# Two staging buffers for the data transforms, transfers spread over a period, and weights loaded a stage earlier, in an eight-core hybrid encoder block

**Trace summary.** The page is one execution under the profiler, slowest core; times in us unless marked ns, Lnnn a source line. Parts: engine busy times, 40 slices in busy tenths (PEclk is TensorE's granted clock), DMA queues, the critical chain, the costliest instruction groups (busy, mean ns, idle before and its releaser), DMA issues. The chain is left out here.

```text
span 862.0 us, 13809 instructions; the slowest of 8 cores (851.5 to 862.0 us)
## 1 busy us (share of the span) xinstructions
PE 714.9 (83%) x5782; PEld 573.7 (67%) x5782; DVE 436.9 (51%) x502; ACT 304.4 (35%) x375; POOL 139.4 (16%) x201
## 2 busy tenths in 40 slices
PE   2779999999999899998749997887868798754566
PEld 1669889899999899887516666554646465524454
DVE  3934456744537998256513422436444556433473
ACT  5722232323425556045412343332424243202141
POOL 4030000000000000000003313343524343001000
PEclk9579999999999999999957998898979899977698
DMA  7742122133451446259481316488474948642070
GB/s 222 243 123 72 52 77 94 51 135 107 136 172 50 147 148 195 97 160 279 135 221 42 122 50 166 112 190 195 101 194 109 221 107 201 201 109 73 20 261 24
DMA packets 63999, 116.68 MB, mean 135 GB/s; under 512 B 5410, under 2 KB 39426, under 8 KB 63042
## 3 DMA queue, kind: packets, MB, share of 16 engines
q1 hardware_dynamic: 55138, 90.59, 36.6%
q0 software_dynamic: 8800, 25.22, 10.7%
HBM read 77.51 MB, written 6.82 MB: 98 GB/s over the span
## 5 line engine op out<-in xcount | busy, mean ns | idle before, releaser
L121 DVE TENSOR_TENSOR win_split<-win_raw,win_split 128x2048 fp32r<-128x2048 f32 x40 | 91.3, 2289 | 51.3 <-ACT win_split L117 51.3
L1414 DVE TENSOR_TENSOR products<-psum,spectra 128x1024 f32<-128x1024 f32 x48 | 58.6, 1220 | 71.0 <-PE psum L1199 70.9
L117 ACT ACTIVATE win_split<-win_raw 128x2048 fp32r<-128x2048 f32 x40 | 76.2, 1911 | 44.8 <-PE psum L624 25.5
L343 PE MATMUL psum<-xa_high,win_split 128*128 128x512 f32 x192 | 78.5, 409 | 2.9 <-PEq L156 2.9
L1046 POOL TENSOR_TENSOR filter_folded<-filter_taps 128x512 f32<-128x512 f32 x48 | 60.3, 1277 | 81.4 <-DVE filter_taps L1393 41.5
L600 PE MATMUL psum<-xe_high,win_split 128*128 128x128 f32 (+2 forms) x320 | 60.9, 286 | 3.5 <-DVE win_split L121 3.5
L600 PEld LDWEIGHTS psum<-xe_high,win_split 128*128 128x128 f32 x320 | 51.6, 196 | 4.3 <-DVE win_split L121 4.1
L345 PE MATMUL psum<-xa_high,win_split 128*128 128x256 f32 x192 | 54.3, 283 | 0.0
L347 PE MATMUL psum<-xb_high,win_split 128*128 128x256 f32 x192 | 54.3, 283 | 0.0
L1393 DVE TENSOR_TENSOR filter_taps<-psum,decay_chunk 128x1024 f32<-128x1024 f32 x24 | 29.4, 1224 | 48.0 <-PE psum L1124 28.5
L1124 PE MATMUL psum<-w_all,h_t 64*128 64x256 f32 x192 | 34.9, 454 | 20.6 <-ACT stage_data L1320 16.5
(11 more groups left out here) (211 smaller groups left out, 1649.1 us busy)
## 6 DMA issues: line engine op xcount, KB each, us to landing
win_raw<-in_w_in SPq DMA_DIRECT2D x40, 1024.0 KB, 6.0
decay_chunk<-in_decay SPq DMA_DIRECT2D x6, 1024.0 KB, 11.3
filter_mid<-stage_filter SPq DMA_DIRECT2D x24, 256.0 KB, 8.8
filter_mid<-stage_filter POOLq DMA_DIRECT2D x24, 256.0 KB, 7.9
x_tok<-in_x_nat SPq DMA_DIRECT2D x8, 512.0 KB, 8.4
wout_raw<-in_w_out SPq DMA_DIRECT2D x4, 1024.0 KB, 13.7
v_tok_d<-z_tok POOLq DMA_DIRECT2D x6, 512.0 KB, 3.1
x_tok_d<-z_tok POOLq DMA_DIRECT2D x6, 512.0 KB, 3.1
```

The costliest lines, as they stand in the source:

```text
L117: act.activation(self.slot(u)[:, 0, :], self.raw[u % self.n_raw][:], ACT.Copy).then_inc(self.high_done, 1)
L121: dve.tensor_tensor(self.slot(u)[:, 1, :], self.raw[u % self.n_raw][:], self.slot(u)[:, 0, :].bitcast(F32), ALU.subtract).then_inc(self.lo ...
L343: pe.matmul(ps[:, 2 * (n % 2), :], w, xa[xp][:, k, 0:512], start=begin, stop=end)
L1414: dve.tensor_tensor(prod.rearrange("p (x k) n -> p x k n", x=2), ps[:, 4 + g % 2, :].rearrange("p (x n) -> p x n", x=2).unsqueeze(2).to_br ...
```

**Timings so far.**

- median of two timed runs: 878.15 us (876.38 and 879.91)
- the profiled execution's own time: 863.79 us
- its span on core 1, the slowest: 862.0 us
- spans of the eight cores: 851.5 to 862.0 us
- mean granted TensorE clock, core 1: 0.908 of full

**Computes.**

```python
proj = rmsnorm(x) @ w_in + b_in                       # 1024 tokens x 1024 channels in
v, x1, x2 = split(short_conv(proj[:, :2304]))         # 768 channels each
k = rfft(filters of length 2048, from a small MLP)    # h = sin(...) @ w4 times a decay, orders 0 and 1
y = x1 * irfft(rfft(v, 2048) * k[:, 0])
y = x2 * irfft(rfft(y, 2048) * k[:, 1])               # skip terms sit in tap 0 of the filters
o = dilated banded attention, 8 heads x 3 groups, ALiBi, q/k normalised
u_h = (y * silu(gate_h)) @ w_hy_out;  u_a = (o * silu(gate_a)) @ w_at_out
out = x + (sigmoid(mg_h) * u_h + sigmoid(mg_a) * u_a) @ w_out
```

**Modification.**

1. **Weights a stage earlier.** `w4z`, `dist` and `w4` are loaded at the end of `own_inputs` by SyncE (`load_early`), into the raw panel buffers, each as its last panel is split. `w4z` has its own semaphore `zero_in`. `zero(0)` now comes ahead of `score(0)`. The VectorE addition of the zero taps, one of 1x768 per order, becomes three of 1x256, laid on three partitions. `v` of chunk 0 is loaded once `zero` is ready, as it lies over `w4z`.
2. **Decay in four parts**, 256 KB each, with a semaphore each: parts 0 and 1 of chunk c+1 are issued at `taps(c, 1)`, parts 2 and 3 at `spectrum(c, 0)`.
3. **Two staging buffers**, one for each order. ScalarE's `first` waits for the transfers of the same order one chunk earlier.
4. **x1 and v in the quiet part**: `x1` of c+1 and `v` of c+3 are issued at `second(c, 1, 1)`, behind the transfers of `inverse(b, 1)`.
5. **Memory moved** so that `p_t` lies over `ybuf`, not over `data_mid_a`; the wait for all heads goes away, and `first(0, 0, *)` stands after `weigh(2)`.
6. **Order.** In the attention steps the spectra of chunk 0 come later, and `taps(2, 0)` moves to the lead. `out` is cut in two: its VectorE part (`gate`) ends the attention steps, its TensorE part follows `second(0, 0, 1)`. In the lead, `first(1, 0, *)` comes before `inverse(0, 0)`, and two spectra come before `inverse(0, 1)`.
7. **In a period**, `own_last(c-1)` comes before `filter(f, 0)`, not after; `filter(f, 2)` before `second(b, 0, 0)`, and `filter(f, 3)` before `second(b, 0, 1)`.

```diff
-    def load_first(self, eng):
+    def load_early(self, eng, panels):
+        last = len(panels.sources)
+        eng.wait_ge(panels.low_done, last - 2)
+        eng.dma_start(self.w4z[0:HD], self.io["w4_zero"]).then_inc(self.zero_in, 16)
+        eng.dma_start(self.w4z[HD:HD + 1], self.io["hy_skip"].rearrange("a o c -> a (o c)")).then_inc(self.zero_in, 16)
+        eng.wait_ge(panels.low_done, last - 1)
         eng.dma_start(self.dist[:], self.io["alibi"]).then_inc(self.dist_in, 16)
+        eng.wait_ge(panels.low_done, last)
         for d in range(2):
             eng.dma_start(self.w4[64 * d:64 * d + HD], self.io["hf_w4"].rearrange("k (o d c) -> k d o c", o=2, d=2)[:, d]).then_inc(self.w4_in, 16)
-        self.load_dec(eng, 0)
+
+    def load_first(self, eng, zero_ready):
+        self.load_dec(eng, 0, 0)
+        self.load_dec(eng, 0, 1)
         eng.dma_start(self.dft[:], self.io["dft"]).then_inc(self.dft_in, 16)
-        self.load_v(eng, 0)
+        self.load_dec(eng, 0, 2)
+        self.load_dec(eng, 0, 3)
...
+        eng.wait_ge(zero_ready, 2 * ZERO_PARTS)
+        self.load_v(eng, 0)
...
     step("second", 0, 0, 0)
     step("second", 0, 0, 1)
-    step("taps", 2, 1)
+    step("out")
+    step("first", 1, 0, 0)
+    step("first", 1, 0, 1)
+    step("taps", 2, 0)
     step("inverse", 0, 0)
     step("second", 0, 0, 2)
     step("second", 0, 0, 3)
-    step("first", 1, 0, 0)
-    step("first", 1, 0, 1)
+    step("taps", 2, 1)
+    step("spectrum", 1, 0)
+    step("spectrum", 1, 1)
     step("inverse", 0, 1)
...
+    of(c - 1, "own_last")
     of(f, "filter", 0)
-    of(c - 1, "own_last")
     of(f, "taps", 2)
...
     of(c, "first", 1, 1)
+    of(f, "filter", 2)
     of(b, "second", 0, 0)
-    of(f, "filter", 2)
+    of(f, "filter", 3)
     of(b, "second", 0, 1)
-    of(f, "filter", 3)
     of(f, "first", 0, 0)
...
-                def last(c, n):
                     if n == 1 and c + 1 < CHUNKS:
-                        sync.wait_ge(r_used, 2 * c + 2)
-                        mix.load_x1(sync, c + 1)
+                        sync.wait_ge(taps_ready, 4 * c + 2)
+                        mix.load_dec(sync, c + 1, 0)
+                        mix.load_dec(sync, c + 1, 1)
+
+                def second(c, o, g):
+
+                    if o == 1 and g == 1:
+                        if c + 1 < CHUNKS:
+                            sync.wait_ge(r_used, 2 * c + 2)
+                            mix.load_x1(sync, c + 1)
+                        if c + 3 < CHUNKS:
+                            sync.wait_ge(d_full, nth["first", c + 2, 0, 1])
+                            mix.load_v(sync, c + 3)
...
                     act.wait_ge(d_full, at)
-                    if at > 2:
-                        for j in range(4 * n, 4 * n + 4):
-                            act.wait_ge(sent_d[j], 16 * ((at - 1) // 2))
-                    act.activation(stage_d[:, 4 * n:4 * n + 4].rearrange("p j h c -> p h j c"),
+                    if c:
+                        for odd in range(2):
+                            act.wait_ge(sent_d[o][n][odd], 32 * c)
+                    act.activation(stages[o][:, 4 * n:4 * n + 4].rearrange("p j h c -> p h j c"),
```

More of the change, by code:

```diff
@@ L815, in attention_steps @@
     step("weigh", 4)
+    step("filter", 1, 0)
+    step("score", 7)
+    step("taps", 1, 2)
+    step("turn", 6)
     step("filter", 1, 1)
-    step("score", 7)
+    step("weigh", 5)
     step("taps", 1, 3)
-    step("turn", 6)
-    step("first", 0, 0, 0)
-    step("weigh", 5)
-    step("first", 0, 0, 1)
     step("turn", 7)
@@ L825, in attention_steps @@
     step("weigh", 6)
+    step("filter", 1, 3)
     step("weigh", 7)
-    step("filter", 1, 3)
-    step("taps", 2, 0)
-    step("out")
+    step("gate")
 def lead_steps(step):
@@ L1031, in spectrum @@
                             panels.load(sync, u)
-                do = dict(score=score, taps=taps, last=last, first=first, inverse=inverse, filter=filter, spectrum=spectrum)
-                mix.load_first(sync)
+                do = dict(gate=gate, taps=taps, second=second, first=first, inverse=inverse, filter=filter, spectrum=spectrum)
+                mix.load_first(sync, zero_ready)
                 all_steps(lambda name, *a: do[name](*a) if name in do else None)
@@ L1448, in own_last @@
                         panels.low(dve, 0)
-                do = dict(score=score, turn=turn, out=out, zero=zero_taps, taps=taps, second=second, last=last_product, own_last=own_last)
+                do = dict(score=score, turn=turn, gate=gate, out=out, zero=zero_taps, taps=taps, second=second, last=last_product, own_last=own_last)
                 all_steps(lambda name, *a: do[name](*a) if name in do else None)
@@ L1572, in program @@
         after_gates = own.at
-        keep["at_gate"] = own.take("attention_gate", [P, 512])
         keep["k_t"] = own.take("keys_t", [P, PAIRS, N_KEYS])
@@ L1585, in program @@
         attend_and_mix(nc, ps, keep, Arena(nc, after_gates, end), mix, panels)
-        merge(nc, ps, keep, panels, last, io, out)
+        merge(nc, ps, keep, panels, last, io, out, stored)
 def transform_tables():
```

149 lines of the change are left out of this document (81 added, 68 removed).

**Effect.** Run time went down by 4.9%.

The changed kernel takes 828.14 us (median of 11 runs, 824.61 to 840.21), against 874.38 (866.42 to 897.65, 10 runs) for the kernel before on the same chip. The ratio is 0.9509, 95% interval 0.9464 to 0.9555: 4.9% faster. In some executions the cores of one die run at a lower clock and the time is some per cent longer; the medians in this document include such executions and the ratios do not, so a ratio is not the quotient of its two medians. The time is the forecast's number, but not by the forecast's account, and that the two agree to a microsecond is luck. On the profiled execution I had predicted 814.1 and it took 819.98, a gain of 43.8 us where 49.7 were forecast; the missing 5.9 us were made up because the median stands 1.010 times above this profile (828.14 / 819.98), not 1.0166 times. As a ratio the forecast was 0.943 (828 / 878.15), outside the interval measured.

A forecast was written before the change was run, and what follows sets the result against it. TensorE sets the time, interrupted by waits followed by half-rate work. Start 10.8, lead 9.7, periods 0 to 4 4.9, 10.6, 7.2, 3.0, 3.5: together 49.7; 863.8 - 49.7 = 814.1, times 1.0166 = 828 us, range 806 to 848.

The forecast's parts named there:

- Start: Start of the attention steps: early weights remove waits, 10.3 us, plus 2 for clock, minus 1.5 for bias row: 10.8 us.
- Lead: End of the attention steps and lead: new order covers waits, 5.7 us, plus 4 of clock loss: 9.7 us.
- With the second buffer ScalarE waits for transfers one chunk old: the waits of TensorE go.: Periods 0 to 2: TensorE's waits of 4.62, 7.62 and 4.26 us go, with 2.3 us a period of half-rate work.
- rival A: The wait moves to `second(c, 1, 0)`, 2.5 us in each of periods 0 to 3; 838 us, chance 0.17.
- Landing of `data_mid_b`: Ahead of `second(c, 1, 0)`: without `x1`, landing comes at 12.0 us, just in time; 0.3 us a period charged.
- Decay, "nobody waits for it": Decay loads in quarters: nothing in the sum hangs on them; smaller transfers cost an estimated 2 us of DMA time a period.
- Period 0: Gain 4.62 + 2.3 - 2.0 for late `back`, 4.9 us; sign: a 3 to 4 us wait before `last(0, 0)`.
- Own rows and filter move: In a period: `own_last` ahead of `filter(f, 0)` saves 0.95 us in periods 1 to 3; moving `filter(f, 2)` gives nothing.
- Period 4: The 9.49 us wait behind output weights and `x1` shrinks as `x1` goes: 3.5 us gained.
- B: The DMA engines become the bound of a period; four periods 4 us longer, 844 us, chance 0.13.
- C: The staging buffer is not what holds TensorE; only start and lead gain, 20.5 us: 857 us, chance 0.04.
- D: Attention steps: the clock does not come back, 0.92 us per us of full-rate work; 880 us and above, chance 0.03.

The follow-up runs named there:

- e11: The changed kernel with `weigh(0)` ahead of `taps(0, 2)` in the attention steps; 826.20 us, ratio to before 0.950.
- e7: The changed kernel with four spectra instead of two ahead of `inverse(0, 1)` in the lead; 827.28 us, ratio to before 0.951.
- e2: The changed kernel with both buffers, but decay (four parts), `x1` and `v` issued at their old places; 860.45 us, ratio to before 0.989.
- e1: The changed kernel with one staging buffer again, loads left where the change put them; 831.03 us, ratio to before 0.957.
- e10: The changed kernel with only the decay (four parts) issued at its old place, `taps(c, 3)`; 829.59 us, ratio to before 0.951.
- e6: The changed kernel with `v` issued behind decay parts 2 and 3 instead of ahead of them; 826.60 us, ratio to before 0.951.
- e8: The changed kernel with `own_last` and filter steps 2 and 3 in their old places of a period; 829.08 us, ratio to before 0.955.
- e9: The changed kernel with `own_last` and filter steps 2 and 3 in old places and `v` behind the decay; 826.15 us, ratio to before 0.950.
- e12: The changed kernel with `w4` loaded later, the edits of e6, e7 and e11, and chunk 3's decay and `v` behind `back`; 815.99 us, ratio 0.938.

**Why the prediction came out, step by step.**

- **Start, forecast 10.8, measured 5.3 (10.6 - 2.4 - 2.9).** The waits of core 1 went as computed (10.3, measured 10.6); over the cores it is 7.9, as core 1 had waited longest. The bias row was priced too low: 1.5 taken, 2.4 measured, inside the bounds of 0 and 3.6. The clock term had the wrong sign: I took 2 us back, and the attention steps of core 1 got 2.9 longer. The same filter step still runs at half rate 13.4 us after `score(1)` in the changed kernel, and at full rate 11.6 us after it in the kernel before (first two rows below). I had read the clock of one execution on one core as a property of the schedule. Over the cores of e11 these steps take 77 to 87 us. The difference between kernels on one core is no larger than between cores in one kernel, so this term should have been zero with bounds of several us.
- **Lead, 9.7, measured 7.7.** The step that failed is the wait before `inverse(0, 1)`: 1.2 forecast, 2.88 measured. e7 shows that the missing part could not have been had there.
- **"With the second buffer ScalarE waits for transfers one chunk old: the waits of TensorE go."** The waits went, 4.62, 7.62 and 4.26 with the clock loss behind them, and the periods of core 1 came within 0.7 to 3.0 us of their terms. The cause named was wrong: this is the step of the prediction that failed, and the total does not show it. The step should have been checked the way rival A was: a second buffer frees the writer, but the reader of the same transfers stands one matmul group further on. e2 measured it, 178.9 against 178.4 before, no gain from two buffers with the old loads; and e1 keeps all but 3.3 us of the gain with one buffer.
- **Landing of `data_mid_b`, "at 12.0: just in time".** I subtracted `x1` as 0.5 MB at 221 GB/s, 2.4 us. Alone it delays by 4 to 5, ahead of the decay by 8.8 (e2 against e10), and without either the transfers land after 3 to 5 us. The 14.4 that I started from was not read off a landing of `data_mid_b` either: the row at 725.17 names a transfer into `data_mid_a` as what released it, and a transfer into `data_mid_b` took 9.3 (SyncE's) and 8.7 us (GpSimd's) in that period. A size was wrong here, and it is what saved the total: the gain that I gave to the buffer came from this term.
- **Decay, "nobody waits for it".** The quartering did no harm that shows: at the old place the four parts land 14.3 us after issue in e2 (median), the whole 14.6 in the kernel before, so the 2 us that I had estimated are not seen. That nobody waits was wrong: VectorE waits 3.56 and 3.90 for it, 0.8 us a period on TensorE (e6), and it hides most of the value of `own_last` (e8, e9). The cost of being issued last was not weighed; I only asked what a load delays, not what delays it.
- **Period 0, 4.9, measured 7.9.** The late `back` was charged 2.0; core 1 shows two waits of 0.39 and 0.37 in place of 1.46. The queue drained somewhat faster than at 221 GB/s: the windows of 3 us from 543 to 552 have 206, 322 and 250. The wait of 3 to 4 us before `last(0, 0)` that I gave as a sign did not come.
- **Own rows and filter move.** 0.95 a period and nothing: both shown, by e9 against e6 and by the exchanged pair of waits.
- **Period 4, 3.5, measured 5.3.** The wait before `second` fell from 9.49 to 3.29, and the row below is still at half rate, as before. `x1` was sized by its bytes here too: e2, with `x1` back ahead, has 40.2 in this period and e10, without it, 36.0.
- **Rivals.** B did not happen: the mean share over period 1 is 0.74 to 0.76 on all cores, and no period is bound by it. C is refuted as put, since the periods did gain, but its core is true: the buffer alone is not what held TensorE. D did not happen; its price should have been 0.84 us for each us by the rows it names (0.95 on 1.13), not 0.92.

The filter step after `score(2)`, in the changed kernel and below it in the kernel before:

```profile
457.15 1.98 PE L1171 MATMUL psum<-filter_folded,dft_sb 64*64 64x256 f32 x16
```

```profile
463.54 1.09 PE L1141 MATMUL psum<-filter_folded,dft_sb 64*64 64x256 f32 x16
```

The wait of period 4 in the changed kernel:

```profile
722.38 0.44 PE L1235 MATMUL psum<-data_mid_b,dft_sb 128*64 128x128 f32 x1 [3.29 <-DMA data_mid_b<-stage_data_b]
```

**What to carry to other kernels.**

When a wait for a transfer is to be removed with a second buffer, look up who reads what that transfer brings: if the reader comes one step later, the buffer moves the wait and only a faster transfer removes it. Don't size a load's effect on others by its bytes; compare bursts with and without it, by the time from issue to landing of those beside it. And ask how much delay the reader can take: here one load ahead of the burst cost TensorE up to 3 or 4 us of waiting, two up to 10. For every load that is moved back in a queue, name the instruction that consumes it and when, even if nothing waited before.

**What the runs showed of the hardware.**

- Half a megabyte (`x1`) ahead of a burst delayed SyncE's `data_mid_b` as much as a megabyte of decay did: from 2.4 to 3.0 us to 6.0 to 8.1, and from 2.8 to 3.1 to 6.5 to 8.8. Ahead of the decay it raised the landing of a quarter-megabyte decay part from 4.5 to 14.3 us. The DMA share at the burst's start was about 1 in both kernels (0.97 with it, 1.00 without); only GB/s told the two apart, 173 and 308.
- The attention steps have a few distinct lengths: in the kernels with the changed order (e11 and e12 aside) every core takes 78 to 79, 81, 85 or 91 us from `score(1)` to `second(0, 0, 0)`. On core 1 of e6, one of 91.3, the granted clock is back at 0.97 by 454 to 460 us, then falls again, to 0.50 in all four windows from 466 to 490, with TensorE busy all the time. The idle time ahead of it is short, 1.70 us. Core 3 of the same run has the same 1.70 us ahead of the same instruction, keeps 1.00 from there on, and takes 78.2 us. The row of core 1 and that of core 3:

```profile
459.93 1.13 PE L1154 MATMUL psum<-w_all,h_t 64*128 64x256 f32 x8 [1.70 <-issue]
```

```profile
449.85 1.14 PE L1154 MATMUL psum<-w_all,h_t 64*128 64x256 f32 x8 [1.70 <-issue]
```

Windows of core 1, then one of core 3 (PE busy first, then PEld, DVE, ACT, POOL, clock, share, GB/s):

```profile
454.00:460.00 6.00, 4.30 (x37) 2.65 (x34) 3.17 (x5) 2.43 (x4) 2.65 (x3) 0.97 0.30 90
...
466.00:472.00 6.00, 6.00 (x27) 3.90 (x20) 0.94 (x1) 1.02 (x1) 0.54 (x1) 0.50 0.30 87
```

```profile
466.00:472.00 6.00, 4.94 (x39) 3.93 (x36) 4.19 (x7) 1.99 (x4) 3.29 (x3) 1.00 0.28 83
```

So the length of that idle time does not decide it, and moving it (e11) did not stop it. Why the clock falls on one core and not on another was not settled.
